# Dilated attention of a hybrid decoder layer: four staging places for key outputs, and a new order of casts, tables and last units

## The diff under test

Four things at once. Later key outputs take turns in four places (two new ones in a part of `attnT` that nothing uses until the first division writes it, which now waits for them). ScalarE holds the cast of such a key back until the next step that isn't a v, or until the next v is out of its bank; a unit that comes in between goes first. The tables of the second chunk are requested only when the first half of the first load is there. The last chunk projects its second half first and takes its units from 3 down to 0; each unit waits only for the keys, queries and values that it reads, and the first of them runs inside the chunk's own steps. Besides, a few small loads share a semaphore with others.

```diff
-"edge": "v4 k4 q0 v1 k5 q1 v2 k0 q2 v3 k1 q3 k2 k3 v0"
+"edge": "v4 k4 q2 v3 k5 q3 v2 k2 q0 k3 v1 q1 k0 v0 k1"
...
-            self.units = [(i, i, i + 1, i == 0) for i in range(4)]
+            self.units = [(i, i, i + 1, i == 0) for i in (range(4) if form == "middle" else (3, 2, 1, 0))]
...
+    def keys_for(self, s):
+        u, prev, own, halo = self.units[s]
+        if self.form != "edge":
+            return self.last("k", "q")
+        blks = [i for i, (lo, hi) in enumerate(self.blocks) for t in (prev, own) if lo <= t * 128 < hi]
+        need = [("k", 2 * i + qd) for i in blks for qd in range(2)] + [("q", 2 * (u // 2) + qd) for qd in range(2)]
+        return ("st", self.n, max(self.steps.index(x) for x in need))
...
+            if ck.n == 15 and s == 12:
+                yield "S", ck, 0
...
+            if ck.n == 15 and s == 14:
+                yield "PV", ck, 0
     last = CHUNKS[-1]
-    for word in "S0 f0 S1 f1 P0 S2 P1 S3 P2 e0 P3 E0".split():
+    for word in "S1 f0 S2 f1 P1 S3 P2 e0 P3 E0".split():
...
+        stA = attnT[:, 0, 0:2048].bitcast(F32).rearrange("p (i a t) -> p i a t", i=2, a=2)
...
-        kout = [sig("kout0"), sig("kout1")]; ...
+        kout = [sig(f"kout{i}") for i in range(4)]; ...
...
-        staged_k = lambda key: ... if KST[key] < KFIRST else stK[:, KST[key] % 2]
-        kout_of = lambda key: kfirst if KST[key] < KFIRST else kout[KST[key] % 2]
-        KPREV = {k: [o for o in KST if KST[o] == KST[k] - 2][0] for k in KST if KST[k] >= KFIRST + 2}
+        staged_k = lambda key: ... if KST[key] < KFIRST else (stA if KST[key] % 4 > 1 else stK)[:, KST[key] % 2]
+        kout_of = lambda key: kfirst if KST[key] < KFIRST else kout[KST[key] % 4]
+        KPREV = {k: [o for o in KST if KST[o] == KST[k] - 4][0] for k in KST if KST[k] >= KFIRST + 4}
...
-            tables(CHUNKS[0]); tables(CHUNKS[1])
+            tables(CHUNKS[0])
+            sp.wait_ge(first_in[0], "all")
+            tables(CHUNKS[1])
...
-                    pe.wait_ge(rope_ok, ck.last("k", "q"))
+                    pe.wait_ge(rope_ok, ck.keys_for(s))
...
-                    pe.wait_ge(DONE, ck.last("v"))
+                    pe.wait_ge(DONE, ck.values_for(s))
...
+            held = []
+            def held_casts():
+                while held:
+                    to, frm, key = held.pop(0)
+                    act.wait_ge(rope_ok, key)
+                    a.copy(to, frm).then_inc(*kcast_ok.tick(key))
+
             for kind, ck, s in attention_order():
                 g, b = ck.g, ck.n % 2
+                if kind not in ("S", "PV", "step") or kind == "step" and ck.steps[s][0] != "v":
+                    held_casts()
...
                     if what == "k" and out_k(ck, s):
                         lo, hi = ck.blocks[x // 2]
-                        act.wait_ge(rope_ok, key)
-                        a.copy(Kb[...], staged_k(key)[:, :, 0:hi - lo]).then_inc(*kcast_ok.tick(key))
+                        held.append((Kb[...], staged_k(key)[:, :, 0:hi - lo], key))
                     elif what == "v":
...
                             a.copy(Vb[:, b, x, :], PS[key]).then_inc(*PS.done(key))
+                        held_casts()
...
                 elif kind == "norm":
+                    if ck.segs[0][0] == 3:
+                        for i in (2, 3):
+                            last = [k for k in KST if KST[k] % 4 == i][-1]
+                            dve.wait_ge(kout[i], last); dve.wait_ge(kcast_ok, last)
```

More of the change, by code:

```diff
@@ L137, in __init__ @@
         steps = {"first": "k0 k1 k2 k3 v0 v1 v2 v3 q0 q1", "second": "k0 k1 k2 k3 v0 q0 v1 q1 v2 v3", "pairs": "v0 k0 q0 k1 v1 k2 q1 k3 v2 v3",
-                 "middle": "v0 k0 q0 v1 k1 q1 v2 k2 q2 v3 k3 q3 k4 k5 v4", "bare": "v4 k2 q0 v1 k3 q1 v2 k0 q2 v3 k1 q3", "edge": "v4 k4 q0 v1 k5 q1 v2 k0 q2 v3 k1 q3 k2 k3 v0"}
+                 "middle": "v0 k0 q0 v1 k1 q1 v2 k2 q2 v3 k3 q3 k4 k5 v4", "bare": "v4 k2 q0 v1 k3 q1 v2 k0 q2 v3 k1 q3", "edge": "v4 k4 q2 v3 k5 q3 v2 k2 q0 k3 v1 q1 k0 v0 k1"}
         form = ("first", "second")[n] if n < 2 else "pairs" if g == 2 else "middle" if g == 1 else "bare" if self.bare else "edge"
+        self.form = form
         self.steps = [(x[0], int(x[1])) for x in steps[form].split()]
@@ L152, in step, with values_for @@
         return ("st", self.n, self.steps.index((kind, x)))
+    def keys_for(self, s):
[5 more added lines that the diff above has]
+        return ("st", self.n, max(self.steps.index(x) for x in need))
+    def values_for(self, s):
+        u, prev, own, halo = self.units[s]
+        return self.last("v") if self.form != "edge" else ("st", self.n, max(self.steps.index(("v", t)) for t in (prev, own)))
     def k_out(self, blk):
@@ L377, in build_program @@
         xa_in = [sig("xa_in0"), sig("xa_in1")]; tab_in = [sig("tab_in0"), sig("tab_in1")]
-        xb_in = sig("xb_in"); tabb_in = sig("tabb_in"); first_in = [sig("first_in0"), sig("first_in1")]; kfirst = sig("kfirst"); rlo_ok = sig("rlo_ok"); amask_in = sig("amask_in"); idb_in = sig("idb_in")
+        xb_in = sig("xb_in"); tabb_in = sig("tabb_in"); first_in = [sig("first_in0"), sig("first_in1")]; kfirst = sig("kfirst"); rlo_ok = sig("rlo_ok"); amask_in = sig("amask_in");
         rope_ok = sig("rope_ok"); kcast_ok = sig("kcast_ok"); vcast_ok = sig("vcast_ok")
-        kout = [sig("kout0"), sig("kout1")]; vout = [sig("vout0"), sig("vout1")]
+        kout = [sig(f"kout{i}") for i in range(4)]; vout = [sig("vout0"), sig("vout1")]
         pm_ok = sig("pm_ok"); rden_ok = sig("rden_ok"); lden_ok = sig("lden_ok")
-        def columns(ck, s):
-            c = 4 if s else ck.segs[0][0]
-            return c, c * 512, min((c + 1) * 512, OWN + 2)
         wset = {2: 0, 1: 1, 0: 0}
@@ L417, in build_program @@
         KFIRST = 8
-        staged_k = lambda key: nflat[:, KST[key] * 512:(KST[key] + 1) * 512].rearrange("p (a t) -> p a t", a=2) if KST[key] < KFIRST else stK[:, KST[key] % 2]
-        kout_of = lambda key: kfirst if KST[key] < KFIRST else kout[KST[key] % 2]
-        KPREV = {k: [o for o in KST if KST[o] == KST[k] - 2][0] for k in KST if KST[k] >= KFIRST + 2}
+        staged_k = lambda key: nflat[:, KST[key] * 512:(KST[key] + 1) * 512].rearrange("p (a t) -> p a t", a=2) if KST[key] < KFIRST else (stA if KST[key] % 4 > 1 else stK)[:, KST[key] % 2]
+        kout_of = lambda key: kfirst if KST[key] < KFIRST else kout[KST[key] % 4]
+        KPREV = {k: [o for o in KST if KST[o] == KST[k] - 4][0] for k in KST if KST[k] >= KFIRST + 4}
         KEND = [k for k in KST if KST[k] == KFIRST - 1][0]
@@ L455, in pool_att @@
             q.dma_start(out=sel[:].rearrange("p a b -> p (a b)"), in_=sel_d).then_inc(*amask_in.tick("sel", 16))
-            q.dma_start(out=oneh[:].rearrange("p a b -> p (a b)"), in_=oneh_d).then_inc(*amask_in.tick("all", 16))
-            q.dma_start(out=idb[:], in_=idf_d).then_inc(*idb_in.tick(0, 16))
+            q.dma_start(out=oneh[:].rearrange("p a b -> p (a b)"), in_=oneh_d).then_inc(*amask_in.tick("oneh", 16))
+            q.dma_start(out=idb[:], in_=idf_d).then_inc(*amask_in.tick("all", 16))
             for ck in CHUNKS[2:]:
@@ L730, in act_att @@
                         lo, hi = ck.blocks[x // 2]
-                        act.wait_ge(rope_ok, key)
-                        a.copy(Kb[:, b, 2 * (x % 2):2 * (x % 2) + 2, lo:hi], staged_k(key)[:, :, 0:hi - lo]).then_inc(*kcast_ok.tick(key))
+                        held.append((Kb[:, b, 2 * (x % 2):2 * (x % 2) + 2, lo:hi], staged_k(key)[:, :, 0:hi - lo], key))
                     elif what == "v":
@@ L957, in build_program @@
         ebl_of = lambda i: Ebls if i == "s" else Ebl[:, i % 2, :]
-        KOUT_END = [[k for k in KST if KST[k] % 2 == i][-1] for i in range(2)]
+        KOUT_END = [[k for k in KST if KST[k] % 4 == i][-1] for i in range(4)]
         VOUT_END = [[k for k in VST if VST[k] % 2 == i][-1] for i in range(2)]
@@ L964, in staged_out @@
         def staged_out(e):
+            for i in range(4):
+                e.wait_ge(kout[i], KOUT_END[i])
             for i in range(2):
-                e.wait_ge(kout[i], KOUT_END[i]); e.wait_ge(vout[i], VOUT_END[i])
+                e.wait_ge(vout[i], VOUT_END[i])
         def over_att(e):
             e.wait_ge(FULL, ("rd", 4, 3)); e.wait_ge(DONE, ("rd", 4, 3)); e.wait_ge(DONE, ("rd", 4, 2))
+            for i in range(4):
+                e.wait_ge(kout[i], KOUT_END[i])
             for i in range(2):
-                e.wait_ge(kout[i], KOUT_END[i]); e.wait_ge(vout[i], VOUT_END[i])
+                e.wait_ge(vout[i], VOUT_END[i])
         def kv_keys(pool, b):
@@ L1073, in sp_gla @@
             q.dma_start(out=useg, in_=useg_d).then_inc(*gconst_in.tick("useg", 16))
-            q.dma_start(out=ind, in_=ind_d).then_inc(*gconst_in.tick("all", 16))
-            q.dma_start(out=gnT[:, 0:2], in_=gnorm_d).then_inc(*gn_in.tick(0, 16))
+            q.dma_start(out=ind, in_=ind_d).then_inc(*gconst_in.tick("ind", 16))
```

(11 more changed lines are left out.)

## The computation

```python
DIL_GROUPS = ((128, 1), (512, 4), (2048, 16))   # window, dilation
qs = [rope(dq[:, :, g], pos) for g in range(N_GROUPS)]
ks = [rope(dk[:, :, g], pos) for g in range(N_GROUPS)]
vs = [dv[:, :, g] for g in range(N_GROUPS)]
new_kv = [jnp.stack([k, v], 2)[:, -min(w, T):] for (w, _), k, v in zip(DIL_GROUPS, ks, vs)]
...
for (w, r), q, k, v, off in zip(DIL_GROUPS, qs, ks, vs, offsets):
    idx = off + t0 + jnp.arange(block)[:, None] - r * jnp.arange(w // r + 1)[None, :]
    kg, vg = jnp.take(k, idx, axis=1), jnp.take(v, idx, axis=1)
    s = jnp.einsum('bthd,btnhd->bthn', qb, kg) * scale      # masked where idx < 0
    pe = jnp.exp(s - m); den = jnp.sum(pe, -1)
    outs.append(jnp.einsum('bthn,btnhd->bthd', pe, vg) / den[..., None])
```

## Baseline

| | us |
|---|---|
| median of 3 runs | 2144.4 |
| the profiled execution, its own time | 2145.32 |
| span of the profiled execution (slowest core, core 5) | 2144.3 |
| spans of the eight cores | 2122.3 to 2144.3 |
| PE busy | 1921.0 (90%) |
| DVE busy | 1319.4 (62%) |
| ACT busy | 921.3 (43%) |
| mean granted TensorE clock, core 5 | 0.965 |

### One profiled run, no edit

How to read it: one execution, slowest core, us unless ns; L and a number is a source line. 1 busy time by engine, 2 the same in 40 slices (tenths; PEclk the granted TensorE clock), 3 DMA queues, 4 the chain that set the end, 5 groups by cost and what they waited for, 6 DMA issues and landing times.

```text
span 2144.3 us, 44495 instructions; the slowest of 8 cores (2122.3 to 2144.3 us)
## 1 busy us (share of the span) xinstructions
PE 1921.0 (90%) x16003; PEld 1056.6 (49%) x16003; DVE 1319.4 (62%) x2294; ACT 921.3 (43%) x1755; POOL 402.7 (19%) x407
## 2 busy tenths in 40 slices
PE   5789999798688989898999999998899999999894
PEld 3556666565334444455565455554444444444442
DVE  3466678578546656465665433349666666567787
ACT  1334233233434534355665322226756565333434
POOL 1000000100345646211110000004300000033332
PEclk9899999999799999999999999999999999999997
DMA  9754742640958888866665565646543221522221
GB/s 163 129 119 105 160 91 53 112 75 4 154 101 173 168 191 167 152 104 122 122 126 108 99 125 99 122 111 206 155 84 70 43 40 31 105 70 70 77 63 62
DMA packets 77865, 231.99 MB, mean 108 GB/s; under 512 B 9042, under 2 KB 38610, under 8 KB 67284
## 3 DMA queue, kind: packets, MB, share of 16 engines
q0 software_dynamic: 41984, 149.80, 41.4%
q1 hardware_dynamic: 35668, 79.35, 11.2%
HBM read 339.21 MB, written 39.70 MB: 177 GB/s over the span
## 4 chain that ended last, share of the span: by engine, by line
PE 59%; DVE 14%; DMA 11%; issue 8%; ACT 5%; POOL 2%; DVEq 1%; ACTq 0%; POOLq 0%; SPq 0%
PE ps L2162 15%; PE ps L1844 10%; PE ps L1200 6%; DMA sb_xr<-kb 6%; PE ps L524 6%; PE ps L531 5%; DVE sb_rtmp L804 3%; PE ps L1290 3%; PE ps L1406 2%; PE ps L2310 2%; PE ps L1194 1%; PE ps L1992 1%; PE ps L542 1%; DVE sb_st L2036 1%; PE ps L1109 1%
## 5 line engine op out<-in xcount | busy, mean ns | idle before, releaser
L2162 PE MATMUL ps<-sb_xT,sb_r 128*128 128x512 bf16 x1280 | 279.5, 379 | 0.0
L524 PE MATMUL ps<-sb_xa,sb_aw 128*128 128x256 bf16 (+1 forms) x1952 | 226.0, 273 | 47.9 <-DMA sb_xa<-xa 20.9
L524 PEld LDWEIGHTS ps<-sb_xa,sb_aw 128*128 128x128 bf16 x1952 | 184.9, 99 | 87.3 <-issue 54.6
L2162 PEld LDWEIGHTS ps<-sb_xT,sb_r 128*128 128x128 bf16 x1280 | 124.4, 98 | 146.3
L804 DVE TENSOR_TENSOR sb_rtmp<-ps,sb_tab 128x1024 f32<-128x1024 f32 (+1 forms) x106 | 124.0, 1170 | 77.2 <-PE ps L524 52.8
L531 PE MATMUL ps<-sb_aw,sb_xa 128*128 128x512 bf16 x552 | 136.0, 391 | 10.2 <-DVE sb_rtmp L804 9.7
L748 ACT ACTIVATE sb_P<-ps 128x1024 bf16<-128x1024 f32 x96 | 92.9, 1019 | 108.1 <-PE ps L542 108.0
L2239 DVE SCALAR_TENSOR_TENSOR sb_cacc<-sb_aext,sb_cw,sb_cacc 128x512 f32<-128x512 f32 x88 | 66.1, 751 | 101.2 <-ACT sb_cacc L2209 101.0
L1200 PE MATMUL ps<-sb_r,sb_xT 128*128 128x512 bf16 x496 | 124.3, 396 | 0.0
L1844 PE MATMUL ps<-sb_xT,sb_wm 128*128 128x512 bf16 x512 | 120.8, 379 | 0.0
L856 DVE TENSOR_TENSOR sb_P<-sb_P,sb_mask 128x1024 bf16<-128x1024 bf16 x96 | 64.5, 690 | 72.1 <-ACT sb_P L748 72.1
(11 more groups left out here) (373 smaller groups left out, 3920.0 us busy)
## 6 DMA issues: line engine op xcount, KB each, us to landing
sb_xT<-xg POOLq DMA_DIRECT2D x16, 1024.0 KB, 11.2
sb_xT<-xk POOLq DMA_DIRECT2D x12, 1024.0 KB, 18.3
sb_kvA<-ka POOLq DMA_DIRECT2D x11, 1024.0 KB, 10.3
sb_kvA<-va POOLq DMA_DIRECT2D x11, 1024.0 KB, 14.8
sb_xa<-xa POOLq DMA_DIRECT2D x10, 1024.0 KB, 13.0
sb_xr<-kb POOLq DMA_DIRECT2D x16, 640.0 KB, 17.4
sb_xr<-vb POOLq DMA_DIRECT2D x16, 640.0 KB, 20.4
sb_r<-wu POOLq DMA_DIRECT2D x20, 512.0 KB, 5.1
```

What stands on the lines that cost most here:

```text
L524: ins = t_.matmul(ps[:, a * 256:a * 256 + n], w[0][:, k, (2 * qd + a) * 128:(2 * qd + a + 1) * 128], src(k), start=k == 0, stop=k == 7)
L2162: ins = t_.matmul(ps[:, 0:n], WU(f)[:, k, col:col + 128], xcols(k, c)[:, 0:n], start=k == 0, stop=k == 7)
```

## Timing with the edit

The kernel now needs 1.3% less time.

| | before | after |
|---|---|---|
| median, us | 2143.26 (4 runs) | 2114.34 (4 runs, 2110.04 to 2120.38) |
| ratio, 95% interval | | 0.9867 (0.9851 to 0.9882) |
| spans of the eight cores, profiled execution | 2122.3 to 2144.3, mean 2132.3 | 2095.3 to 2115.4, mean 2104.4 |
| end of attention's last division, mean of the cores | 563.6 | 538.4 |
| granted clock of the cores | 0.965 to 0.971 | 0.968 to 0.974 |

The change is 28.9 us faster. On the mean of the cores 25.2 us are gained by the end of attention; the rest of the span is 1568.7 us before and 1566.0 after, so what attention gains is passed on.

The account below looks back on a forecast made before the run. TensorE, fullest in attention, was taken to be held up by VectorE, itself waiting for places. Gains of 18 + 2 + 7 + 3 = 30 us gave 2114 us, range 2101 to 2132.

Parts of the forecast that it names:

- the mechanism forecast: Attention: with four places a key waits for the store of the fourth before it, so both long waits should go.
- One detail of it: Attention: with four places, a place has about two chunk-halves more to come free.
- 18 us for the two longest single waits of TensorE: Attention: both long waits for places should go, about 9 us each of TensorE's time, 18 together.
- 2 for the clock: Attention: perhaps 2 us more where the clock falls after such a long gap.
- The held-back casts, forecast at 7 us: First-group chunks: holding the cast back frees the second unit's exponentials; 7 us over six chunks.
- the 1.2 us a chunk forecast: First-group chunks, 23.15 us each: gain taken from freeing the exponentials, 1.2 us a chunk over six chunks.
- the bound of 1.7 us a chunk: First-group chunks: the casts' gain is bounded by TensorE's idle time, 4.40 of 60 us, or 1.7 us a chunk.
- One unit out of the tail, forecast at 3 us: End of attention, TensorE busy 25.72 of 40 us: one unit of four moves into the chunk's steps, about 3 us.
- The late tables, forecast at 0: Start: only which load comes first changes; everything after the first step needs the second half; 0 us.
- That what attention gains passes on whole: Stages behind attention start when it ends, so the whole sum, 30 us, passes on.
- The way to a slower kernel: Later stages: denser matmuls granted a lower clock; 2% less over 1921 us costs 38 us, giving 2152; slower chance 0.04.

## Review

### Why the prediction was right, and where its steps were not

The prediction was 2114 us; 2114.34 were measured. The total is right, in part by luck: its terms are not, and they miss in opposite directions.

**The main cause.** In the kernel before, VectorE had to wait for a staging place in which the store of the second key before was still under way, on the mean of the cores for 27.3 us in the attention stage. With four places instead of two and nothing else changed, these waits fell to 1.0 us, the stage ended 24.9 us earlier (563.6 to 538.7 us on the mean of the eight cores) and the kernel took 0.9854 of its time (0.9799 to 0.9909); with all four parts of the change the stage ended 25.2 us earlier. That was the mechanism forecast. One detail of it was off: with four places a store in the third of the stage's 16 chunks has two keys more time to end, which is one half of that chunk and not two; that was enough, although the stores there still took 18 to 21 us.

**The size was put too low in both of its terms.** Forecast were 18 us for the two longest single waits of TensorE (8.7 and 9.3 us) and 2 for the clock. Nearly all of VectorE's waits for stores lie in the third and the thirteenth chunk, and with the four places alone these two got 12.9 and 14.5 us shorter, 27.4 together. Of this 22.1 us are idle time of TensorE, since the shorter waits around the two long ones went too, and 5.3 us are matmuls that no longer ran slow: the same work took 61.8 us at a granted clock of 0.87 and then 56.5 at 1.00. The other stretches of the stage got 2.5 us longer. VectorE's own waits, 27.3 us, come out as much as the two chunks gained, but that is in part chance: a VectorE wait of 10.0 us held TensorE up for 8.7, and the slower clock made up the rest.

**The held-back casts, forecast at 7 us, gave nothing net.** The step that failed is that holding a cast back only frees what stands behind it. In the first group it did, and more than the 1.2 us a chunk forecast: with the places alone chunks 5 to 8 took 23.2 us each, with the held casts besides 21.3. That is past the bound of 1.7 us a chunk, which was scaled down from 60 us that hold no whole number of chunks; over one whole chunk TensorE was idle for 2.1 us before, and for 0.4 after. But a chunk of the second group ends with a key and then an output v. There the held cast stands behind two more pieces of ScalarE's work, and the scores of the next unit need it: they waited 2.15 us instead of 0.61, at times with the matmuls behind them at half rate. Chunks 10 to 12 grew from 100.7 to 107.8 us together, and the thirteenth lost about 2.5 us (38.0 with the held casts, 35.4 without). With the casts of that group alone put back to their old place, the stage ended 11.2 us earlier than in the kernel after (527.2 against 538.4), of which about 1 us lies ahead of that group. Alone, with two places, the held casts ended the stage 1.4 us later than before.

**One unit out of the tail, forecast at 3 us, gave 0 to 1.6.** Alone, it made the tail 1.6 us shorter, but the chunk that took the unit in got 1.5 us longer; TensorE had been busy there for 65.40 of 74 us already (core 5). With the four places and the held casts the stretch of both is 1.3 to 1.6 us shorter than with the places alone.

**The late tables, forecast at 0,** moved the first half of the first load about a microsecond to the front and the second half as much to the back. No difference in the end of the second chunk could be told from the spread between kernels.

**That what attention gains passes on whole** held: behind the last division there are 1568.7 us before and 1566.0 after, and 1564.6 to 1571.1 in all the kernels tried. The way to a slower kernel, a lower clock in the later stages, didn't come: the granted clock was 0.968 to 0.974 after, 0.965 to 0.971 before.

So the forecast had about 5 us too little for the places and about 10 too much for casts and tail. What closed the gap of 5 us between the 30 forecast and the 25.2 of the stage is 2.7 us behind the stage, which are within the spread just named, 1.0 between the mean of the cores and the medians, and 1.1 by which the median before was lower than the one that the forecast started from. That the total came out to a microsecond is luck.

### What to carry to other kernels

Where an in-order engine waits for a buffer and feeds the fullest engine, price all the idle time of the fullest engine in the chunks where that happens, not only its longest waits, and add the slower matmuls behind them: here 22.1 and 5.3 us, where the two longest waits gave 18. The deeper ring of places didn't make the stores faster (18 to 21 us beside the loads still); it took the wait for them off the path, here in the two chunks where the stores met a burst of loads. Before work is moved behind "the next thing", follow each place in the order where that happens, above all the last item before a change of phase: there the next thing may be longer, and the consumer may be right behind it. A sum that comes out right is no proof of its terms; the marks between stages are in the trace already and show each.

### What the runs showed of the hardware

A store of 128 KB takes 1.9 us where the DMA engines are mostly idle (mean busy share 0.27) and more than ten times as long beside loads. Two answers on the DMA queues of the kernel before, core 5 (tiles, queue, operation, count, KB each, median us to landing), first of 300 to 345 us, then of 88 to 106 us, where the weights of the next group are loaded and the DMA engines are busy throughout:

```profile
kvk<-sb_stK SPq DMA_DIRECT2D x4, 128.0 KB, 1.9
```

```profile
kvk<-sb_stK SPq DMA_DIRECT2D x1, 128.0 KB, 21.4
```

The loads are issued by GpSimd and the stores by SyncE. The Trainium skill, "DMA: Bandwidth & Descriptors", section "Issuing engines are not separate DMA queues", says that DMAs from different engines end up on the same 16 engines and interleave there; the two numbers above agree. It fits that the two long waits of VectorE, 10.0 and 10.3 us, fell on the third and the thirteenth chunk, where the DMA engines are busy with loads while these waits last (the two stores of sample keys issued between 385 and 410 us took 16.0 us); no run here moved the loads away to show it.

Behind the two long waits TensorE ran at the lower of its two clock levels, 1.2 GHz. These are its matmuls in the kernel before, core 5 (start, duration, idle before them and its releaser): sixteen of 256 columns took 3.30 us behind the wait of 8.74 us and 1.91 in a dense stretch, sixteen of 136 columns 1.97 us behind the wait of 9.33 us and 1.11 later.

```profile
106.28 3.30 PE L524 MATMUL ps<-sb_xa,sb_aw 128*128 128x256 bf16 x16 [8.74 <-DVE sb_rtmp L804]
...
404.64 1.97 PE L524 MATMUL ps<-sb_xB,sb_aw 128*128 128x136 bf16 x16 [9.33 <-DVE sb_rtmp L804]
...
410.24 1.91 PE L524 MATMUL ps<-sb_xa,sb_aw 128*128 128x256 bf16 x16
411.98 1.11 PE L524 MATMUL ps<-sb_xB,sb_aw 128*128 128x136 bf16 x16
```

A wait of 2.15 us was once followed by matmuls at half rate (3.49 us for eight, not 1.90; granted clock 0.66 from 290.0 to 294.6 us), and once not. The stretch of the kernel after, core 5:

```profile
290.00:294.60 4.60, 3.80 (x40) 1.62 (x41) 1.38 (x2) 2.39 (x4) 0.00 (x0) 0.66 0.86 121
```

The Trainium skill, "TensorE: Matmul & The Clock Gate", section "HAM oscillation — how this bites in real kernels", describes this: while TensorE waits between two groups of matmuls the clock goes to its lower level, and the next group starts there. The trace agrees for the waits of 8.74 and 9.33 us, and shows that after one of 2.15 us it can go either way.
